# The last expert of a mixture: the previous expert's down matmuls moved together, ahead of most of gate and up

## The edit

Only the order around the last expert is altered. Its group of twelve pieces was gate 0, up 0, down 0, gate 1, up 1, down 1 and so on; now it is gate 0, the four pieces of the fifteenth expert's down, and then up 0, gate 1, up 1, gate 2, up 2, gate 3, up 3. The transfers and the matmuls take the same new order. VectorE takes the fifteenth expert's result after the fifth of these pieces and thus ahead of the sixteenth's hidden values, where it stood behind them. The counts that ScalarE, VectorE and SyncE wait for are set to the new order.

```diff
         ORDER = [0, 1, 8, 2, 3, 9, 4, 5, 10, 6, 7, 11]
         USED = [0, 1, 3, 2, 4, 6, 5, 7, 9, 8, 10, 11]
+        LAST_ORDER = [0, 8, 9, 10, 11, 1, 2, 3, 4, 5, 6, 7]
+        LAST_FIRST = 12 * (EXPERTS - 1) - 4
...
-            return r + 1 if r < 8 else r - (r - 8) % 12 + USED[(r - 8) % 12] + 1
+            return r + 1 if r < 8 or r >= LAST_FIRST else r - (r - 8) % 12 + USED[(r - 8) % 12] + 1
...
-            return 8 if e == 0 else 12 * e + 7
+            return 8 if e == 0 else 12 * e + (7 if e < EXPERTS - 1 else 8)
...
-            e, j = (r - 8) // 12 + 1, ORDER[(r - 8) % 12]
+            e, j = (r - 8) // 12 + 1, (ORDER if r < LAST_FIRST else LAST_ORDER)[(r - 8) % 12]
...
-            for e in range(1, EXPERTS):
+            for e in range(1, EXPERTS - 1):
                 expert(e, e % 2, 12 * e - 4)
+
+            def last_expert(e, s):
+
+                pe.wait_ge(s_hh, START + 2 * e)
+                tokens_in(e)
+                for i, j in enumerate(LAST_ORDER):
+                    if j < 8:
+                        gate_up(s, j, LAST_FIRST + i)
+                    else:
+                        down(e - 1, 1 - s, 2 * (j - 8), LAST_FIRST + i)
+                        down(e - 1, 1 - s, 2 * (j - 8) + 1, LAST_FIRST + i)
+
+            last_expert(EXPERTS - 1, 1)
...
             def result(e, s):
                 dve.wait_ge(s_added, START + e)
-                dve.wait_ge(s_used, START + 12 * e + 20)
+                dve.wait_ge(s_used, START + (12 * e + 20 if e < EXPERTS - 2 else LAST_FIRST + 5))
...
             hidden(0, 0)
             gathered_later(2)
-            for e in range(1, EXPERTS):
+            for e in range(1, EXPERTS - 1):
                 hidden(e, e % 2)
                 result(e - 1, 1 - e % 2)
                 gathered_later(e + 2)
+            result(EXPERTS - 2, EXPERTS % 2)
+            hidden(EXPERTS - 1, 1 - EXPERTS % 2)
             last_result(EXPERTS - 1, 1)
```

## The program it belongs to

```python
xs = x[bidx, idx]
h = (jax.nn.silu(jnp.einsum('becd,edf->becf', xs, p['w_gate']))
     * jnp.einsum('becd,edf->becf', xs, p['w_up']))
y = jnp.einsum('becf,efd->becd', h, p['w_down']) * g[..., None].astype(x.dtype)
return jnp.zeros_like(x).at[bidx, idx].add(y)
```

## Baseline

| | before |
|---|---|
| profiled execution | 2283.09 us |
| its span | 2281.2 us |
| PE busy | 2156.1 us (95%) |
| DVE / ACT / POOL busy | 842.6 / 545.1 / 649.0 us |
| read from HBM | 587.07 MB |
| granted TensorE clock, mean | 0.99 |
| share of the chain that ended last: PE / DMA | 75% / 18% |

### Its profile

How to read it: one execution, slowest core, us unless ns; L and a number is a source line. 1 busy time by engine, 2 the same in 40 slices (tenths; PEclk the granted TensorE clock), 3 DMA queues, 4 the chain that set the end, 5 groups by cost and what they waited for, 6 DMA issues and landing times.

```text
span 2281.2 us, 59422 instructions
## 1 busy us (share of the span) xinstructions
PE 2156.1 (95%) x25462; PEld 1486.3 (65%) x25462; DVE 842.6 (37%) x2017; ACT 545.1 (24%) x1485; POOL 649.0 (28%) x684
## 2 busy tenths in 40 slices
PE   5999999999999999999998799999999999999988
PEld 3458888777776777644444676766666666666664
DVE  4125442366767767546536111111111111111101
ACT  3001111145544544434436100000000000000000
POOL 0244774156454555357734200000000000000000
PEclk9999999999999999999999899999999999999999
DMA  9942231344444453786732999999999999999996
GB/s 369 386 108 57 58 96 61 86 146 145 133 135 136 140 153 111 266 302 210 237 116 110 351 358 412 415 414 414 414 415 414 414 418 405 414 403 414 411 404 246
DMA packets 184212, 610.11 MB, mean 267 GB/s; under 512 B 16671, under 2 KB 93177, under 8 KB 156173
## 3 DMA queue, kind: packets, MB, share of 16 engines
q1 hardware_dynamic: 151672, 552.52, 62.7%
q10 hardware_dynamic: 30644, 43.31, 6.0%
q0 software_dynamic: 1632, 10.49, 2.3%
HBM read 587.07 MB, written 19.20 MB: 266 GB/s over the span
## 4 chain that ended last, share of the span: by engine, by line
PE 75%; DMA 18%; DVE 2%; issue 2%; ACT 1%; SPq 1%; ACTq 1%; DVEq 0%; POOL 0%; POOLq 0%
PE PS L2018 17%; PE PS L1668 14%; DMA work<-in_w_gate 13%; PE PS L1810 12%; PE PS L2032 9%; PE PS L1490 8%; PE PS L1432 3%; PE PS L1367 2%; DMA hT_<-in_w_gate 2%; PE PS L1662 2%; DMA mixT_<-in_w_gate 1%; PE PS L1394 1%; DMA work<-in_w_ada 1%; PE PS L1633 1%; PE PS L2058 1%
## 5 line engine op out<-in xcount | busy, mean ns | idle before, releaser
L2018 PEld LDWEIGHTS PS<-hT_,work 128*64 128x64 f32 x11904 | 426.9, 140 | 120.7 <-issue 68.4
L2018 PE MATMUL PS<-hT_,work 128*64 128x80 f32 x11904 | 442.9, 235 | 52.2 <-DMA work<-in_w_gate 25.2
L2832 POOL TENSOR_TENSOR work<-work 128x512 f32<-128x512 f32 x240 | 321.3, 1339 | 280.2 <-ACT work L1126 269.9
L1810 PE MATMUL PS<-work,mixT_ 128*128 128x512 f32 x640 | 282.4, 596 | 0.0
L2910 POOL DMA_INDIRECT out_y<-mixT_,work x15 | 21.5, 1434 | 811.3 <-DVE mixT_ L2708 811.3
L1343 ACT ACTIVATE hT_<-PS 128x480 f32<-128x480 f32 x16 | 9.1, 570 | 891.9 <-PE PS L2018 891.9
L1668 PE MATMUL PS<-hT_,work 128*128 128x320 f32 x768 | 221.5, 435 | 0.0
L1490 PE MATMUL PS<-work,hT_ 128*128 128x256 f32 x960 | 212.8, 381 | 1.0 <-DMA work<-in_w_in 1.0
L1810 PEld LDWEIGHTS PS<-work,mixT_ 128*128 128x128 f32 x640 | 119.1, 190 | 141.6 <-issue 141.6
L1126 ACT ACTIVATE work<-work,cT 128x512 f32<-128x512 f32 x256 | 174.7, 716 | 123.2 <-DMA work<-in_w_ada 56.3
L1490 PEld LDWEIGHTS PS<-work,hT_ 128*128 128x128 f32 x960 | 180.8, 190 | 26.2 <-DMA work<-in_w_in 1.4
(11 more groups left out here) (348 smaller groups left out, 2447.7 us busy)
## 6 DMA issues: line engine op xcount, KB each, us to landing
work<-in_w_gate SPq DMA_DIRECT2D x47, 2048.0 KB, 22.8
work<-in_w_up SPq DMA_DIRECT2D x46, 2048.0 KB, 27.9
work<-in_w_down SPq DMA_DIRECT2D x45, 2048.0 KB, 27.6
work<-in_w_in SPq DMA_DIRECT2D x80, 512.0 KB, 5.1
work<-in_w_ada SPq DMA_DIRECT2D x147, 256.0 KB, 2.7
work<-in_w_ada SPq DMA_DIRECT2D x16, 2048.0 KB, 16.5
work<-in_w_ada ACTq DMA_DIRECT2D x109, 256.0 KB, 3.2
mixT_<-in_w_up SPq DMA_DIRECT2D x10, 2048.0 KB, 27.4
```

Source lines behind the costliest of these rows:

```text
L1810: last = pe.matmul(bank(tt), mix_at(k)[:, tt * P:(tt + 1) * P], w_out_ring[(2 * n + k // 8) % 3][:, k % 8, :], start=(k == 0), stop=(k == ...
L2018: last = pe.matmul(hidden_at(u, f)[64 * h:64 * h + 64, :], w[:, k % 4, f // 2, f % 2, 64 * h:64 * h + 64], xsT[s][:, k, :], start=opens, s ...
L2832: TT_(acc_ctx[p % 3], acc_ctx[p % 3], prod[i % 2], ALU.add).then_inc(s_padd, 1)
```

## Timing with the edit

The kernel needs nearly the same time, 0.25% more.

The changed kernel took 2289.70 us (median of 12 runs, 2288.92 to 2294.11) where the kernel before took 2284.43 us in the same comparison: a ratio of 1.0025, with a 95% interval from 1.0017 to 1.0033. It is slower by about 5 to 6 us, and 2289.70 lies above the range of the prediction.

A forecast was written before the change was run, and what follows sets the result against it. The stream of weights at 418 GB/s was taken to bound the last two experts. The new order gains 1.3 us and the early scatter costs 2.5, so +1.2 us: 2283.9 us, range 2281.2 to 2286.6.

The forecast's parts named there:

- the last piece of up: Sixteenth expert's end: with nothing else left, TensorE needs 4.6 us for this piece once it lands.
- its slower case: Last experts: scatter costs the stream twice 2.5 us or more, plus TensorE instruction pauses; 2287.5 us, slower by over 0.2% 0.07.
- The landing of the last weights: Last piece before the sixteenth's down, now up: lands at about 2243.6 us, 2.5 us later with the early scatter.
- The scatter's price: Fifteenth expert's scatter, some 40 us earlier in the full stream: 2.5 us of stream lost, delaying the last up.
- The exposed hidden values: Between the last up and last down: ScalarE and VectorE work that nothing covers any longer, 1.6 us.
- The last down: Sixteenth expert's down, behind its hidden values: 20.6 us, as in the profile before.
- The forecast of +1.2 us: Whole change: 1.3 us gained by the new order against 2.5 us lost to the scatter; end behind last matmul unchanged.

## Afterwards

### Why the prediction was wrong

The forecast was 2283.9 us, 1.2 us more than the 2282.74 known for the kernel before, and no change that counts. The measured ratio is 1.0025 (1.0017 to 1.0033), 2289.70 us against 2284.43. Step by step:

**The main cause is the supply of TensorE's instructions, which the prediction took as free.** It priced the last piece of up at 4.6 us behind its landing. TensorE was through with it 9.7 us after it landed (2244.2 to 2253.90 us), 5.1 us more than priced. Of these, 3.4 us are two pauses of TensorE (1.56 and 1.84 us) with all its weights there; the rest is work on the piece before, for which it was late.

Instructions come in blocks of 16.4 KB, 128 matmuls with their weight loads, and while the DMA engines are full of weights a block takes 5.9 to 6.5 us. Each pause of the changed kernel ended 2.4 to 2.7 us behind such a block. With an eighth of down between two eighths of gate and up, TensorE uses a block in about 6.15 us, and seldom waits. With seven eighths of gate and up in a row it uses one in 4.6 us and pauses up to 1.84 us at a block.

With the fifteenth expert's down spread out again, the scatter late, and up still last and the hidden values still exposed, the pauses went and the kernel took 2283.70 us, a ratio of 1.0008 (0.9998 to 1.0018) to the kernel before. With the order of the change and only the scatter late, the pauses stayed and it took 2287.82 us. With the order of the change and the last eleven transfers cut to slivers, the seven eighths ran through in 31.2 us; with whole transfers and no wait for weights they took 42.0.

Part of the lateness is the clock, which the prediction left out as well. Soon after a wait of 2.67 us for weights the granted clock stood at 0.50 for some 3 us, and 221 matmuls took 9.54 us. With the scatter late the clock stayed full and 221 took 7.83. Over the last 291 matmuls of gate and up and the two pauses in them both kernels took 14.18 us, and the one with the late scatter was through with them 1.4 us earlier (67.3 us behind the start of the last expert, against 68.7). So the early scatter with its waits for weights and the fall of the clock cost that end 1.4 us together; how much of it is the clock isn't shown.

The Trainium skill, in "Runtime: NRT & Kernel Launch", section "Instruction fetch mechanics", says that an engine's instructions are refilled in blocks of 16 KiB, 256 instructions, by a DMA queue of their own; the 16.4 KB packets and the 128 matmuls between pauses agree. It also says that the cost is mostly hidden; here that holds roughly with down matmuls in between (16.1 us of pauses in 967), and not for bare gate and up in a full stream, and the measurement decides.

**The warning stood in the trace of the kernel before.** The first expert runs its eight eighths back to back, and there TensorE made pauses of up to 2.2 us that no semaphore explains: from one restart to the next, 128 matmuls took 6.47 us in place of 4.65, with a pause of 1.82. The prediction read only the end of the trace. It named instruction pauses in its slower case, but without a price from that stretch.

**The landing of the last weights came out right, by two errors that cancel.** It was put at 2243.6 us plus 2.5 us for the scatter, 59.2 us behind the start of the last expert, and measured at 59.0. With the scatter put back late it was 55.2, where 2243.6 us without the scatter is 56.7: the stream was 1.5 us earlier than priced, and the scatter cost it more than 2.5 us.

**The scatter's price was too low, and it hardly mattered.** An early scatter was put at 2.5 us of stream; with it put back late, the last up landed 3.8 us earlier behind the start of the last expert, 3.5 us of them counted from its issue. But TensorE was through with that piece only 1.4 us earlier, since the blocks of instructions then set the pace, and the kernel took 2287.82 us, a ratio of 1.0026 (1.0016 to 1.0035), no better than the change itself. "The last up lands that much later, and so the end" was true of the landing and not of the end.

**The exposed hidden values were right,** forecast at 1.6 us and measured at 1.65. With a last down that doesn't wait for them the kernel took 2286.87 us, 1.8 us (by the ratios) to 2.8 us (by the medians) less than the change, and was still slower than before.

**The last down was taken at 20.6 us and took 23.4 in the profile of the change.** The granted clock stood at 0.50 (1.2 GHz) for its first 5 us, behind pauses of 1.56, 1.84 and 1.65 us in a row. At full clock behind the same wait it takes 20.85 us, as three other kernels show, so the clock cost 2.5 us of the profiled run.

The forecast of +1.2 us with the 5.1 and the 2.8 us, less 0.2 for the landing, makes 8.9; the two profiles differ by 8.9 us from the start of the last expert to its last matmul. The median over the runs moved less, 5.3 us, a little under 1.2 + 5.1. How many of those runs had the half-clock stretch isn't known. The kernel with the late scatter had the same kind of pauses and the same wait, the one without the wait had the pauses, and both ran their last down at full clock; why the clock fell in this one stays open.

### What to carry to other kernels

An order of matmuls has a price in instructions too: count the instructions in each microsecond of each stretch, and compare with the pace at which the instruction queue brings blocks while the data stream is full. Small matmuls (here 128 with 128 loads in 4.6 us) want long ones between them, even where all their weights have landed. Before a reorder, look in the trace for a place where the kernel already runs the new pattern, and read its idle time with no releaser.

### What the runs showed that was not expected

- A block of instructions needs 5.9 to 6.5 us in the full stream of weights, though the blocks take only 0.6% of the DMA engines' time; with the engines 16% busy they came in under 4.5 us.
- The slow pace outlasted the full stream: in the changed kernel the DMA share was down to about half from 2250.6 us on, and the pause of 1.84 us that ended at 2252.42 us was as long as any. A mean share of a half can still be a full queue on some of the sixteen engines; that wasn't tried.
- One scatter of 80 rows took 3.5 to 3.8 us out of the weights' stream, about the time of three quarters of a 2 MB piece (5.02 us).
- The clock fell to 0.50 behind single waits for weights of 2.67 us (in the changed kernel) and 3.1 us (with the down spread out again), and not behind one of 2.62 us in the kernel before, where the 128 matmuls that follow took 4.65 us. So the wait alone doesn't tell when it falls.
